# One modulation slab ahead of the first norm, interleaved small products, and an earlier combination in the late expert blocks

**Trace summary.** How to read it: one execution, slowest core, us unless ns; L and a number is a source line. 1 busy time by engine, 2 the same in 40 slices (tenths; PEclk the granted TensorE clock), 3 DMA queues, 4 the chain that set the end, 5 groups by cost and what they waited for, 6 DMA issues and landing times.

```text
span 1661.4 us, 24559 instructions
## 1 busy us (share of the span) xinstructions
PE 1471.6 (89%) x9594; PEld 1173.7 (71%) x9594; DVE 877.0 (53%) x2235; ACT 473.9 (29%) x1258; POOL 291.6 (18%) x260
## 2 busy tenths in 40 slices
PE   2999999898888888898888899999999888888888
PEld 1888887798888888888788747888755544445445
DVE  5787756977777777777775546521342111111112
ACT  1152212444444444444443312210211111111111
POOL 0000000354445444444444100000000000000000
PEclk7999999999999999999999999999999998999999
DMA  9554786799999999999999986566579999999996
GB/s 390 230 203 152 296 336 259 325 420 421 420 418 413 419 416 421 420 416 420 419 415 421 369 329 255 202 264 252 194 313 391 429 430 432 429 430 434 430 432 279
DMA packets 57112, 595.76 MB, mean 359 GB/s; under 512 B 6464, under 2 KB 6848, under 8 KB 8000
## 3 DMA queue, kind: packets, MB, share of 16 engines
q1 hardware_dynamic: 20160, 326.12, 47.5%
q0 software_dynamic: 36864, 268.45, 39.0%
HBM read 593.50 MB, written 1.05 MB: 358 GB/s over the span
## 4 chain that ended last, share of the span: by engine, by line
PE 54%; DMA 32%; DVE 10%; issue 2%; ACT 1%; SPq 0%; POOL 0%; DVEq 0%; POOLq 0%
PE bank L644 20%; DMA weight_slabs<-in_w_moe 17%; PE bank L865 15%; DMA gathered_rows<-in_expert_uv,work 10%; PE bank L988 5%; DMA weight_slabs<-in_expert_uv,work 3%; PE bank L891 3%; PE bank L800 2%; PE bank L965 2%; DVE weight_slabs L1696 1%; DVE gathered_rows L1696 1%; PE bank L663 1%; DVE weight_slabs L1349 1%; PE bank L1016 1%; DMA columns<-in_columns 1%
## 5 line engine op out<-in xcount | busy, mean ns | idle before, releaser
L865 PE MATMUL bank<-work,weight_slabs 128*128 128x128 f32 x2048 | 271.7, 295 | 68.4 <-ACT work L1212 68.3
L865 PEld LDWEIGHTS bank<-work,weight_slabs 128*128 128x128 f32 x2048 | 264.3, 209 | 79.6 <-ACT work L1212 77.1
L865 PE MATMUL bank<-work,gathered_rows 128*128 128x128 f32 x2048 | 250.1, 278 | 20.9 <-ACT work L1212 20.9
L865 PEld LDWEIGHTS bank<-work,gathered_rows 128*128 128x128 f32 x2048 | 241.4, 193 | 31.8 <-ACT work L1212 29.2
L1696 DVE CUSTOM_DVE_ANT_0 gathered_rows<-gathered_rows,work 128x1024 f32<-128x1024 f32 x128 | 156.8, 1227 | 141.5 <-DMA gathered_rows<-in_expert_uv,work 141.5
L644 PE MATMUL bank<-hT,weight_slabs 128*128 128x256 f32 x992 | 219.8, 382 | 0.7 <-ACT hT L1069 0.7
L1285 POOL DMA_INDIRECT gathered_rows<-in_expert_uv,work x128 | 143.3, 1120 | 437.4 <-DVE work L1667 297.9
L644 PEld LDWEIGHTS bank<-hT,weight_slabs 128*128 128x128 f32 x992 | 188.6, 191 | 30.5 <-issue 2.8
L1285 POOL DMA_INDIRECT weight_slabs<-in_expert_uv,work x128 | 148.1, 1157 | 203.9 <-PE bank L865 199.6
L988 PE MATMUL bank<-weight_slabs,work 128*32 128x512 f32 x992 | 130.5, 673 | 48.8 <-DMA weight_slabs<-in_w_moe 47.6
L1696 DVE CUSTOM_DVE_ANT_0 weight_slabs<-weight_slabs,work 128x1024 f32<-128x1024 f32 x128 | 151.6, 1222 | 37.0 <-DMA weight_slabs<-in_expert_uv,work 36.9
(11 more groups left out here) (329 smaller groups left out, 1613.5 us busy)
## 6 DMA issues: line engine op xcount, KB each, us to landing
weight_slabs<-in_w_moe SPq DMA_DIRECT2D x29, 4096.0 KB, 23.8
weight_slabs<-in_slabs SPq DMA_DIRECT2D x55, 2048.0 KB, 12.1
weight_slabs<-in_w_moe SPq DMA_DIRECT2D x35, 2048.0 KB, 20.1
gathered_rows<-in_w_moe SPq DMA_DIRECT2D x2, 2048.0 KB, 14.6
weight_slabs<-in_slabs SPq DMA_DIRECT2D x2, 1024.0 KB, 10.5
gathered_rows<-in_expert_uv,work POOLq DMA_INDIRECT x128, 13.3
weight_slabs<-in_expert_uv,work POOLq DMA_INDIRECT x128, 12.0
weight_slabs<-in_slabs SPq DMA_DIRECT2D x1, 1664.0 KB, 28.4
```

The source lines that it names most:

```text
L865: last = nc.tensor.matmul(ps[c // 2][:, (c % 2) * T + t * P:(c % 2) * T + (t + 1) * P], row_at[k][:, D + c * P:D + (c + 1) * P], diag[:, k ...
```

**Old kernel.**

| what | value |
|---|---|
| median of 3 runs | 1662.12 us (1661.51 to 1664.16) |
| the profiled execution's own time | 1663.22 us |
| its span | 1661.4 us |
| mean granted clock of PE, as a share of full speed | 0.957 |
| busy: PE, DVE, ACT | 1471.6 us, 877.0 us, 473.9 us |
| chain that ended last, share by engine | PE 54%, DMA 32%, DVE 10% |
| the first `hT` product (DVE L1332) starts | 40.35 us |
| PE work on `hT` (L644) starts | 41.43 us |
| DMA share and rate, 1450 to 1550 us | 1.01, 432 GB/s |
| DMA share and rate, 1550 to 1661 us | 0.88, 376 GB/s |

**Computes.**

```python
# start of block 1
mod = silu(c) @ w_ada + b_ada                      # 6*1024 values: shift1, scale1, ...
h = rms_norm(x, norm1_g) * (1 + scale1) + shift1
proj = h @ w_in                                    # c_q (256), c_kv (128), k_rope (32), lru_x (1024), ...
...
# end of block 2, for each expert block of tokens xb with expert e
hid = silu(xb @ w1[e]) * (xb @ w3[e])
y = (hid @ w2[e]) * weight
out.at[token].add(y)
```

**Change tried.** Three things are changed.

At the start, DVE handles the slab ada1 ahead of the first norm instead of behind it. The sum of squares is computed with x as the stationary operand and one column of ones as the moving one, so that it comes out as two columns (one for each 128 tokens) and not as 256 columns; the inverse root then works on 128x2 values. DVE spreads the result on two diagonals (128x128 each), PE multiplies them by a matrix of ones, and the eight scaling products read the result from a bank of PE's accumulator memory. A new entry `ss1r` in the plan of banks shifts the later banks of the rotation by one.

Then the 16 small products for k_rope (32 columns wide) are no longer a group of their own ahead of the first lx0 products: each is followed by one of the 16 lx0 products. `ckr` is reported done after the last small product, one product before lx0.

In the expert blocks from the fifth on, `combine` of the block before comes ahead of the first matrices and no longer behind the picking of tokens.

```diff
 # PE, the start
-        sum_squares("ss1", 0)
-        w = slab3(8, A0)(slab("in_small"))
+        pe.wait_ge(zero_ready, 1)
+        b = begin("ss1")
+        nc.tensor.matmul(b[:, 0:TT], zero, ones[:, 0:TT], start=True, stop=False)
+        pe.wait_ge(square_ready, 4)
+        for k in range(DC):
+            for t in range(TT):
+                last = nc.tensor.matmul(b[:, t:t + 1], sqx[:, k, t * P:(t + 1) * P], ones[:, 0:1], start=False,
+                                        stop=(k == DC - 1 and t == TT - 1))
+        done(last)
+        b = begin("ss1r")
+        pe.wait_ge(rstd_diag, 1)
+        for t in range(TT):
+            last = nc.tensor.matmul(b[:, t * P:(t + 1) * P], ones, newt[:, t * P:(t + 1) * P], start=True, stop=True)
+        done(last)
         pe.wait_ge(dots_done, 3)
         keep_running("cq", 3)
+        w = slab3(8, A0)(slab("in_small"))
         feature_pair("cq", w, 0, hT, DC, fresh=0)
...
+        wl = slab3(8, 512)(slab("in_lx0"))
+        bl = begin("lx0")
         for t in range(TT):
             for k in range(DC):
                 last = nc.tensor.matmul(b[:, T + t * KRC:T + (t + 1) * KRC], hT[:, k, t * P:(t + 1) * P],
                                         w[:, k, QC + KVC:A0], start=(k == 0), stop=(k == DC - 1))
+                if t == TT - 1 and k == DC - 1:
+                    done(last)
+                last = nc.tensor.matmul(bl[:, t * T:(t + 1) * T], wl[:, k, t * P:(t + 1) * P], hT[:, k, :], start=(k == 0), stop=(k == DC - 1))
         done(last)
-        feature_pair("lx0", slab3(8, 512)(slab("in_lx0")), 0, hT, DC)
 # PE, the expert blocks
-            pe.wait_ge(xt_out, n1)
             pe.wait_ge(y0_out, n1)
+            if ahead:
+                pe.wait_ge(y1_out, n1)
+                pe.wait_ge(placeT_out, n1)
+                combine(1 - par)
+            pe.wait_ge(xt_out, n1)
...
-            else:
+            elif not ahead:
                 pe.wait_ge(placeT_out, n1)
                 combine(1 - par)
 # DVE, the start
-        stream_norm(0, "ss1", "n1")
-        for i in range(1, 4):
+        slab_dots("ada1")
+        b = take("ss1")
+        freed("ss1", V.tensor_scalar(var[:, 0:TT], b[:, 0:TT], 1.0 / D, EPS, ALU.mult, ALU.add))
+        V.nop().then_inc(var_ready, 1)
+        inverse_root(NORMS["n1"], TT)
+        for t in range(TT):
+            ins = V.tensor_scalar(newt[:, t * P:(t + 1) * P], ident, rst[:, t:t + 1], None, ALU.mult)
+        ins.then_inc(rstd_diag, 1)
+        for i in range(2, 4):
             slab_dots(f"ada{i}")
...
-        scaled(0)
+        rstd_rows = take("ss1r")
+        scaled(0, rstd_rows[:, 0:T])
+        freed("ss1r", V.nop())
```

More of the change, by code:

```diff
@@ L190, in make_plan @@
 def make_plan():
-    pl = [("ss1", "D", []), ("cq", "D", []), ("ckr", "D", ["in_small"]), ("lx0", "D", []), ("sscq", "D", [])]
+    pl = [("ss1", "D", []), ("ss1r", "D", []), ("cq", "D", []), ("ckr", "D", ["in_small"]), ("lx0", "D", []), ("sscq", "D", [])]
     pl += [(f"lx{i}", "D", [f"in_lx{i // 2}"] if i % 2 else []) for i in range(1, 4)]
@@ L383, in program @@
     zero_ready = sem("zero_ready")
-    silu_ready, square_ready = sem("silu_ready"), sem("square_ready")
+    silu_ready, square_ready, rstd_diag = sem("silu_ready"), sem("square_ready"), sem("rstd_diagonal_ready")
     var_ready, std_ready = sem("var_ready"), sem("std_ready")
@@ L974, in _, with expert_block @@
         wait_emptied(pe, "cnt")
-        def expert_block(n1, par, slots, values, first=False):
+        def expert_block(n1, par, slots, values, first=False, ahead=False):
             s1, s3, s2 = slots
@@ L979, in expert_block @@
             ws = [slab3(8, 512)(slot_view(s1)), slab3(8, 512)(slot_view(s3))]
+            pe.wait_ge(y0_out, n1)
+            if ahead:
+                pe.wait_ge(y1_out, n1)
+                pe.wait_ge(placeT_out, n1)
+                combine(1 - par)
             pe.wait_ge(xt_out, n1)
-            pe.wait_ge(y0_out, n1)
             pe.wait_ge(slab_loaded[s1], v1)
@@ L1026, in _ @@
                 slots = BLOCK_SLOTS[4 + par]
-                expert_block(i * 2 + (par + 1), par, slots, [i * 16 + (pair_base[slots[0]] - 16), loads_of_slot[slots[1]], i * 16 + (pair_base[slots[2]] - 16)])
+                expert_block(i * 2 + (par + 1), par, slots, [i * 16 + (pair_base[slots[0]] - 16), loads_of_slot[slots[1]], i * 16 + (pair_base[slots[2]] - 16)], ahead=True)
         pe.wait_ge(placeT_out, npair * 2 + 1)
@@ L1123, in _ @@
         A(sqx[:, :, :], xT[:, :, :], ACT.Square).then_inc(square_ready, 4)
-        root(1, T)
+        root(NORMS["n1"], TT)
         modulated(0)
@@ L1328, in stream_norm, with scaled @@
             inverse_root(NORMS[norm], T)
-        def scaled(n):
+        def scaled(n, rstd=rst[:, 0:T]):
             for c in range(DC):
-                V.scalar_tensor_tensor(out=hT[:, c, :], in0=xT[:, c, :], scalar=amul[:, n, c:c + 1], in1=rst[:, 0:T],
+                V.scalar_tensor_tensor(out=hT[:, c, :], in0=xT[:, c, :], scalar=amul[:, n, c:c + 1], in1=rstd,
                                        op0=ALU.mult, op1=ALU.mult).then_inc(scaled_ready, 1)
```

**Effect.** Run time stayed within half a per cent, down by 0.17%.

The changed kernel took 1659.13 us (median of 22 executions) and the kernel before 1662.43 us (median of 22 beside them); the ratio is 0.9983, 95% interval 0.9975 to 0.9992, which is 1.3 to 4.2 us. One execution of either kernel was disturbed (8315.47 and 2136.11 us) and is left out of the ratio. The profiled execution took 1657.30 us, its span was 1655.5 us and PE's mean granted clock 0.971.

The account below looks back on a forecast made before the run. DVE was taken to set the pace at the start and the DMA to bound the late expert blocks; 2.5 us from the front plus 1.9 us from the last block gave 4.4 us, 1657.7 us, range 1654.5 to 1660.9.

Parts of the forecast that it names:

- Step 1: At the start: DVE handles ada1, there near 19.9 us, in its idle time; hT starts near 36.5, not 40.35: 3.9 us gained.
- Step 2: Small products interleaved with lx0: no gain expected, PE idles some 1.4 us for DVE's squares; front nets 2.5 us.
- Step 3: Late expert blocks: bound by the DMA, full at 432 GB/s with much queued, so steady blocks gain nothing.
- strongest way to a slower time: Late blocks: delayed loads drain the DMA queue 0.3 us in some 28 blocks, 8.4 us lost, 1668 us; slower 0.07.
- Step 4: Last block: combination starts at 1640.2, holds first matrices past 1642.39 by about 1.5 us; net gain 1.9 us.

**Why the prediction was right or wrong.**

The main cause of the measured gain is two-fold. In the last expert block, adding the previous block's output (the combination) no longer stands behind the arrival of the last 4 MB load: from the start of the first matrices to the end of the span it took 15.6 us instead of 19.0. And DVE finished what the first hT product needs 3.5 us earlier (4 us in the profiled execution), since the slab ada1 is handled in time that it had waited, and the norm works on 2 columns (1.9 us instead of 4.45). Both were given back in part: 1.6 us by the interleaved small products and 1.5 to 1.8 us by a late load at the entry to the stream of expert weights. With the combination ahead from the 19th expert block on as the only change, the kernel took 1658.29 us beside 1661.82 before (ratio 0.9979): 3.5 us gained, where the whole change gave 2.8, though the intervals of the two overlap.

**The forecast was 1657.7 us, 4.4 us gained; 1659.13 us were measured, within its range of 1654.5 to 1660.9. By the ratio the gain is 2.8 us, of 1.3 to 4.2: less than forecast.** That is 0.17%, so the outcome held most likely, faster by over 0.2%, did not come; the one given 0.31, within 0.2%, did, though the interval reaches to 0.25%. The traces give 3.5 (start, against the mean of four traces with the start as before) less 1.6, and 3.4 less 1.5: 3.8 us. That lies within the interval too; nothing in the traces stands for the 1.0 us between 3.8 and 2.8.

**Step 1, DVE handles the slab ada1 while it waits for the sum of squares, and the arrival of the slab limits what that gives, 3.9 us: right.** The forecast had ada1 there at 19.9 us and hT on DVE at 36.5; DVE began on ada1 at 19.91 and hT at 36.30. With the slab ahead alone, and the norm on 256 columns, DVE began hT at 39.01 and PE at 40.09 us, where both changes gave 37.47. So the short norm brought 2.6 us on PE and the place of the slab 0.9, against an average of 41.0 us in four traces of the unchanged start. Together it was 3.5 us and not 3.9 that the start gained. Those four vary from 40.48 to 41.43 us with the length of PE's sum of squares, 5.21 to 6.12 us, for which DVE waited; hT followed 20.2 us behind its end in each. With the slab ahead DVE no longer waits for that sum, and hT began at 37.47 and 37.51 us in the two traces with the new start.

**Step 2, the interleaving of the small k_rope products with the lx0 products hides nothing and lets DVE's squares be waited for, 1.4 us: right.** Both groups together took 10.64 us before and after, and PE then idled 1.39 us. With the small products alone put back as a group, the stretch from the first hT product to the first product on gathered rows took 270.59 us against 272.20, 1.6 us. Steps 1 and 2 together gave 1.9 us where 2.5 were forecast. The small products take 3.65 us for 32 instructions, 0.114 us each, though only 32 columns move: this is the time of one load of 128 stationary columns (3.76 us for 32, 0.117 us each). My reading of the unchanged 10.64 us is that behind each small instruction one such load stays exposed, interleaved or not. The Trainium skill, page "TensorE: Matmul & The Clock Gate", section "LDWEIGHTS (loading the stationary operand)", states that a load's time goes by its columns, divided by 1.2 in ns; for 128 columns that is an estimate of 107 ns. The trace agrees to about 10%, at 117 ns.

**Step 3, steady blocks gain and lose nothing: right for those that wait for a load, wrong at the entry.** The forecast took the DMA for full with much queued in all late blocks. Blocks 5 to 8 come before that: their weights are there and PE's chain sets their pace. Between the first matrices of block 4 and those of block 5 PE now does two combinations, and 16.4 us pass instead of 12.07; from then on a block takes 12.93 us instead of 11.8 to 12.2. The first load of the loop therefore goes out 20.24 us after block 4's start instead of 15.91 (with the combination ahead as the only change), at a time when the queue is short. Over the 5 us that follow the DMA moves 318 GB/s instead of 452, which is 0.67 MB or 1.6 us at 430 GB/s, and the last block starts 1.5 to 1.8 us later relative to block 4. With the combination ahead only from block 19 on, the loss was gone (397.67 us against 397.49 before and 399.23 with all late blocks changed). The forecast had named this very mechanism as its strongest way to a slower time, and priced it in each of 28 blocks; it was paid once. In the stream itself the DMA moved 430 GB/s, and 431 before. The Trainium skill, page "DMA: Bandwidth & Descriptors", section "Where 436 GB/s comes from", puts the ceiling of the 16 ports at 435.2 GB/s. By that ceiling the stream, at 430 GB/s, has little room to make up such a loss, and the trace agrees: the last block still starts 1.5 to 1.8 us late, where the loss at the entry is 1.6 us.

**Step 4, in the last block the combination starts when the previous block's second output copy ends, and pushes the first matrices 1.5 us past their load, net 1.9 us: this is the step that failed.** It took the end of that copy, 1640.2 us, or 2.2 us ahead of the last first matrices, from the kernel before. But the combination inside the previous block had moved ahead too, so its copy came earlier as well: in the changed kernel the copy ended at 1634.49 us, 5.45 us ahead of the last first matrices, the combination at 1638.28 us, and the first matrices waited 1.65 us more for their load. The full 3.4 us are gained. With the combination ahead in the last pair of blocks only, the first matrices did start without any wait for the load, 2.2 us later than they could have; but 1.7 us of that are a low granted clock in block 30 (its first matrices took 5.34 us instead of 3.64), so the push itself is some 0.5 us, an estimate from one trace. It was luck that the sum of step 4 (1.9 us) came out near the net of the expert blocks (1.7 us with this part alone): the loss overlooked in step 3 is about as large as the one wrongly put in step 4.

**What to carry to other kernels.**

Work moved ahead of a product is free only where that product waits for something else. In a loop bound by loads, look at its first iterations too: data that were fetched ahead make them bound by compute, the queue is short there, and one late issue is kept to the end. And when the same move is made in every iteration, take the times of the last one from a loop in which all have moved, not from the loop before.

**What the runs showed of the hardware that was not expected.**

- A product that moves one column costs PE what its stationary load costs: the 32 one-column instructions of the short norm took 6.97 us and their loads 6.95, the 16 instructions with 256 columns took 6.12 us before, both at the start. The short form saved time on DVE and ACT alone; it did not cost any here since DVE was busy until 24.5 us.
- At the very start, from 15 to 22 us, PE is slow and uneven while its granted clock reads 1.00: a load of 128 columns took 0.217 us there and 0.117 us at 52 us, and the same 16 instructions of the sum of squares took 5.21 to 6.51 us in five traces. What makes the difference stays open.
- PE's granted clock fell once between hT and the gather stage in each of the seven traces, to 0.5 (1.2 of 2.4 GHz) for some 3.4 us. It fell at 229 to 232 us in the kernel before and the four built from it, at 282 us in the changed kernel, and at 52 us with the small products put back as a group. In the last case PE had run the small products just before, in the kernel before the short products of the attention and a wait of 0.69 us, in the changed kernel it had waited 2.23 us. Where it came about 1.7 us were lost. Distances over the whole stage agreed within 0.3 us in kernels with the same work (270.38 to 270.62 us), and short ones did not.
- In the expert blocks of the kernel before the first matrices took 5.0 to 6.6 us instead of 3.64 in about every third block, mostly after a wait of 2.9 us for the load, and this cost nothing, as the next block waits for its load in any case. With the combination ahead the waits are shorter, 0.86 and 1.6 us, and no block has such a fall; the granted clock of the stream is 1.00 instead of 0.96, and the time is not shorter for it.
- The stage of expert blocks is more regular than the one ahead of it: block 4 to last took 397.49, 397.42 and 397.67 us in three kernels, while the stretch from gather to block 4 took 932.85, 931.97 and 932.57 us in the same three.
